# Two transformer blocks on one core: the bias band table and the weight pieces change places in block 2's projections

**Profiler page.** How to read it: one execution, slowest core, us unless ns; L and a number is a source line. 1 busy time by engine, 2 the same in 40 slices (tenths; PEclk the granted TensorE clock), 3 DMA queues, 4 the chain that set the end, 5 groups by cost and what they waited for, 6 DMA issues and landing times. The chain is left out here.

```text
span 3781.6 us, 43106 instructions
## 1 busy us (share of the span) xinstructions
PE 3465.9 (92%) x16869; PEld 2477.3 (66%) x16869; DVE 1757.3 (46%) x2962; ACT 1145.6 (30%) x1903; POOL 593.7 (16%) x403
## 2 busy tenths in 40 slices
PE   5999876999987988789999899999798899999999
PEld 3666664444436865457887788888685457877887
DVE  2335655444453735553333443334564564345445
ACT  3113522111122235443222422221335544323221
POOL 2000001000004233123220100000345123311000
PEclk8999788999998999999999999999899999999999
DMA  7883033999966110002112321211621003224232
GB/s 272 329 321 121 3 113 149 414 416 416 415 260 202 52 26 11 9 37 87 67 45 89 123 67 56 67 58 65 197 63 35 9 37 109 81 100 154 89 100 89
DMA packets 155049, 506.21 MB, mean 134 GB/s; under 512 B 11132, under 2 KB 66292, under 8 KB 131836
## 3 DMA queue, kind: packets, MB, share of 16 engines
q1 hardware_dynamic: 139196, 401.22, 28.8%
q0 software_dynamic: 11504, 74.75, 5.7%
q10 hardware_dynamic: 4176, 27.85, 1.9%
HBM read 475.72 MB, written 28.08 MB: 133 GB/s over the span
## 5 line engine op out<-in xcount | busy, mean ns | idle before, releaser
L3178 PE MATMUL ps<-hT_hi,w_lo 128*128 128x512 f32 (+1 forms) x720 | 257.7, 358 | 0.0
L3178 PE MATMUL ps<-hT_lo,w_hi 128*128 128x512 f32 (+1 forms) x720 | 257.5, 358 | 0.0
L3178 PE MATMUL ps<-hT_hi,w_hi 128*128 128x512 f32 (+1 forms) x720 | 256.6, 356 | 0.0
L3184 PE MATMUL ps<-w_hi,h_hi 128*128 128x512 f32 x640 | 253.7, 396 | 0.0
L3184 PE MATMUL ps<-w_hi,h_lo 128*128 128x512 f32 x640 | 253.7, 396 | 0.0
L3184 PE MATMUL ps<-w_lo,h_hi 128*128 128x512 f32 x640 | 253.6, 396 | 0.0
L2180 PE MATMUL ps<-wp_hi,hT_hi 128*128 128x512 f32 (+2 forms) x608 | 222.4, 366 | 29.0 <-POOL wp_lo L2130 28.0
L2392 PE MATMUL ps<-Z 64*128 64x256 f32 (+3 forms) x576 | 198.5, 543 | 30.8 <-DVE small L2534 11.6
L3201 ACT ACTIVATE w_hi<-ring 128x2048 fp32r<-128x2048 f32 x62 | 118.4, 1909 | 336.8 <-PE ps L3184 326.8
L2182 PE MATMUL ps<-wp_hi,hm_lo 128*128 128x512 f32 (+2 forms) x608 | 220.2, 362 | 0.0
L2181 PE MATMUL ps<-wp_lo,hT_hi 128*128 128x512 f32 (+2 forms) x608 | 219.8, 361 | 0.0
(11 more groups left out here) (502 smaller groups left out, 7433.7 us busy)
## 6 DMA issues: line engine op xcount, KB each, us to landing
pj<-in_expert_w_up_dram SPq DMA_DIRECT2D x32, 2048.0 KB, 11.1
pj<-in_expert_w_down_dram SPq DMA_DIRECT2D x32, 2048.0 KB, 12.4
ring<-in_expert_w_gate_dram SPq DMA_DIRECT2D x32, 2048.0 KB, 12.5
ring<-in_ffn_w_dram SPq DMA_DIRECT2D x64, 1024.0 KB, 5.3
ring<-in_w_in_dram SPq DMA_DIRECT2D x58, 1024.0 KB, 5.4
Z<-in_w_mod_dram POOLq DMA_DIRECT2D x24, 2048.0 KB, 8.2
Z<-in_w_ada_dram POOLq DMA_DIRECT2D x8, 2048.0 KB, 8.7
ring<-in_w_out_dram SPq DMA_DIRECT2D x12, 1024.0 KB, 10.1
```

What stands on the lines that cost most here:

```text
L3178: last = nc.tensor.matmul(bank(i % 8, c1 - c0), W[a][:, k, :], r[:, k, c0:c1], start=(k == 0 and r is hhk and a == 0), stop=(k == KT - 1 a ...
L3184: last = nc.tensor.matmul(bank(i % 8), H1[hb % 2][a][:, k, P * what:P * what + P], W[b][:, k, :], start=(k == 0 and a == b), stop=(k == 3 ...
```

**Starting point.**

- time, median of 3 runs: 3784.85 us (3779.43 to 3787.64)
- profiled execution, its own time: 3783.74 us
- its span in the trace: 3781.6 us
- mean granted TensorE clock: 0.957
- TensorE (PE) busy: 3465.9 us, 92%
- VectorE (DVE) busy: 1757.3 us, 46%
- ScalarE (ACT) busy: 1145.6 us, 30%
- GpSimd (POOL) busy: 593.7 us, 16%

**Reference program.**

```python
h  = modulate_2(rms_norm_2(x, g_norm1[i]), sh1, sc1)        # 512 tokens
hc = modulate_2(rms_norm_2(ctx, g_norm1[i]), mc[0], mc[1])  # 256 tokens
p  = h @ w_in[i]
pc = hc @ w_in[i][:, :(N_CTX_COLS if last else N_IN_COLS)]
...
bias = rpb[:, dr[None, :, None], dc[:, None, :]]            # rpb: 8 heads x 15 x 31
s_loc = einsum('bhqd,bhkcd->bhqkc', q_r, k_band) * scale + bias
s_loc = where(col_in[:, None, :], s_loc, NEG_INF)
```

**Change tried.** The issue of the band table leaves `sp_params2` and becomes a function of its own, called ahead of the fifth piece (x = 4) instead of the third (x = 2). GpSimd's wait for the band and its table load move from x = 2 to x = 4, and the two halves of the masking from x = 4 and 5 to x = 6 and 7. Nothing else changes.

```diff
@@ sp_params2 @@
             sp.wait_ge(rp_ok, l + 1)
             sp.dma_start(rpt[0:120, 48:79], I["na_rpb_2"][l].rearrange("h r c -> (h r) c")).then_inc(rp_in, 16)
+
+        def sp_bands(sp, l):
             sp.wait_ge(rp_in, 32 * l + 16)
             sp.wait_ge(x_out, X_OUT[l + 1, 0])
             sp.dma_start(rpbd.ap()[l].rearrange("r (m n) -> r m n", n=P), rpt[0:120, :].unsqueeze(1).broadcast_to([120, 64, P])).then_inc(rp_in, 16)
@@ sp_proj @@
                 if x == 2:
                     sp.wait_ge(stage_done, f0)
                     sp_params2(sp, l)
+                if x == 4:
+                    sp_bands(sp, l)
                 if x == 2:
                     sp.wait_ge(first_lo_ok, first_piece("proj", l, 1))
                 if x > 2:
@@ pool_proj @@
-                if x == 2:
+                if x == 4:
                     pool.wait_ge(rp_in, 32 * l + 32)
                     load_table(pool, l, 0)
-                if x in (4, 5):
-                    make_table(pool, l, 0, x - 4)
+                if x in (6, 7):
+                    make_table(pool, l, 0, x - 6)
                 w = proj_width(l, R, x)
```

**Estimate beforehand.** The prediction took TensorE to bound both layers' projections, except for one gap per layer caused by the band table. A gain of 30 us less a returning 3 us wait gave 27 us: 3758 us, range 3751 to 3769.

**After the run.** Faster: a run takes 0.8% less time than it did.

The kernel with the change takes 3752.59 us (median of 4 runs, 3750.37 to 3757.84), against 3782.14 us before (median of 4, 3776.69 to 3787.64). The ratio is 0.992, with a 95% interval of 0.9908 to 0.9933: 29.5 us less by the medians, 25 to 35 us by the interval. The forecast was 3758 us, 3751 to 3769.

A forecast was written before the change was run, and what follows sets the result against it.

The forecast's parts named there:

- TensorE bounds the stage but for this gap: Both layers' projections: TensorE has no idle time, 45 matmuls per full window, except one gap per layer, 15.5 and 12.5 us.
- the forecast need of the fifth piece: Second layer's projection: TensorE needs the fifth piece two short pieces after it ran dry at 2714.5, near 2736.
- the transfer and GpSimd both stood behind the band: Third weight piece: its transfer on SyncE's queue and GpSimd's subtraction both follow the band, some 36 us; moving them frees 28.0 us.
- the band would land sooner at its new place: Band ahead of the fifth piece: expected quicker than 36 us, as the activations' store is then nearly through.
- a wait of 3 us would come back at the fifth piece: Second layer, fifth piece: a stall of 8 us if the band takes 36 us, put at 3 us for a quicker band.
- the slow restart cost 1.1 us per layer: TensorE after each gap: 40 matmuls instead of 45 at 0.87 of the clock, about 1.1 us per layer, saved without the gap.
- the two masked halves fit GpSimd's idle time: Seventh and eighth pieces: the two table halves, some 4 us of GpSimd each, fit its idle time there.
- 30 us at most: Both layers' projections: upper limit of the gain, from 28.0 us of waits freed and about 1.1 us per layer of slow restart.

**Why the prediction was right about the gain, and what it mis-sized.**

The main cause of the gain: in each layer TensorE ran dry before the third weight piece, for 15.5 and 12.5 us, because the piece's transfer (on SyncE's queue) and GpSimd's subtraction that makes its low part both stood behind the 3840 KB band table. The change took both out from behind it, and the waits went from 28.0 us to nothing.

- **That TensorE bounds the stage but for this gap.** Right. After the change it works without idle time, 45 matmuls touching a window of 10 us, through the stretch in which it had stood. The forecast took these 45 for a rate of 4.5 per microsecond; such a count includes matmuls cut by the window's edges, and in the timeline one begins every 0.232 us, 4.3 per microsecond. So a piece takes 16.7 us with six token tiles and 11.1 us with four, not 16 and 10.7. This slip moved the forecast need of the fifth piece by under 1 us.
- **That the transfer and GpSimd both stood behind the band.** Right, and the runs show that, with a band that lands in some 36 us, both had to move. With GpSimd's part of the change alone the kernel took 3785.76 us against 3784.69 before (ratio 0.9995 to 1.0017): ScalarE then waited 28.7 us for the transfer. With SyncE's part alone it took 3793.46 us (1.0018 to 1.0037): GpSimd then waited 28 us for the later band. The wait row named GpSimd as releaser; before the change GpSimd was only the last in a chain that began at the DMA queue.
- **That the band would land sooner at its new place.** Right. It landed in 27.4 and 25.0 us instead of 35.4 and 36.9. Sending only ScalarE's 3072 KB store of the activations later, with the band left ahead of the third piece, gave landings of 27.5 and 26.2 us, waits of 7.3 us in place of 28.0, and 3764.41 us against 3784.69 (ratio 0.9938 to 0.997): the store beside the band was the difference. The Trainium skill ("DMA: Bandwidth & Descriptors", section "Issuing engines are not separate DMA queues") says that transfers started by the scalar, sync or GpSimd engine run on the same 16 DMA engines and interleave; this run agrees with it, 35.4 us beside the store and 27.5 without.
- **That a wait of 3 us would come back at the fifth piece**, since the band now goes ahead of that one. This term was mis-sized: there is none. The second layer's fifth piece was ready some 2.5 us before TensorE needed it. The forecast reckoned 8 us if the band landed in 36 us, and took 3 for a quicker one, which means a landing in about 31; it took 25.0. The steps from the band to the usable low part were as forecast (2711.07 to 2722.1, 11 us against about 10).
- **That the slow restart cost 1.1 us per layer** (the forecast reckoned that TensorE begins slowly again after each gap). Too low: 1.75 us in the first layer and 2.2 in the second. The figure of 1.1 was read from one 10 us window, which left out the first microsecond of work at half clock. After the gaps the first 9 and 11 matmuls took 3.84 and 4.78 us, at a granted clock of 0.50 (1.2 GHz) all but the end, against 2.09 and 2.55 us at 1.00. The length of the stage bears it out. From the start of the activations' low parts to the issue of the second table's loads it went from 225.5 to 207.4 us in the first layer, and from 182.4 to 167.6 us in the second: 18.1 and 14.8 us less, 2.6 and 2.3 more than the waits.
- **That the two masked halves fit GpSimd's idle time.** Right: after the change TensorE has no wait for a low part in either layer, at the seventh and eighth pieces as elsewhere.

With both sizes mended the sum is 28.0 us of waits and 4 us of slow restarts, 32 us, which the two stages of the traces bear out (32.9), against 29.5 by the medians and 25 to 35 by the interval. So the forecast of 30 us at most, less 3, erred twice to the same side. That 27 still came within 2.5 us of the medians is in part luck. The span of the profiled executions fell by 25.9 us only. The rest of the program varies by some microseconds from run to run: from the second table's loads of the first layer to the activations' low parts of the second, where all kernels do the same, the profiled executions took 1306.9 us before and 1311.2 after, and 1304.7 to 1310.8 in the four kernels with parts of the change or the later store. So what was not recovered there is not laid to the change.

**What to carry to other kernels.**

When a wait names one engine, follow it back past that engine before moving anything: if the awaited work has two ways to be late (its data behind a large transfer on the queue, its engine behind the same transfer in program order), freeing one of them may gain nothing. Here one half of the change left the time as it was, and the other made it longer. Send what the bounding engine needs first, and give a bulky side transfer the stretch where the next thing that stands behind it is needed late. Look also at what runs beside such a transfer: delaying one store that had no hurry gave back 11 to 23 us, where the reordering gave 25 to 35.

**What the hardware showed that was not expected.**

A store from another engine's queue slowed the band by 8 to 11 us (35.4 to 27.5 us without it, 36.9 to 26.2 us, for 3840 KB), and the band slowed the store by about 12 (22.2 and 21.6 us beside it, 9.7 us without it, for 3072 KB). After gaps of 15.5 and 12.5 us TensorE came back at a granted clock of 0.50 and did its first 9 and 11 matmuls at it, so that a gap cost about 2 us more than its wait row says. A gap of 3.2 us, in the kernel that sent the band after the third piece only, was also followed by about 3 us at 0.50, and that layer's projection took 5.0 us more than after the whole change.
